# An encoder layer on eight cores: place of the norm table's load, and form of a root's seed

**Profiler page.** The page is one execution under the profiler, slowest core; times in us unless marked ns, Lnnn a source line. Parts: engine busy times, 40 slices in busy tenths (PEclk is TensorE's granted clock), DMA queues, the critical chain, the costliest instruction groups (busy, mean ns, idle before and its releaser), DMA issues.

```text
span 2839.4 us, 40084 instructions; the slowest of 8 cores (2828.3 to 2839.4 us)
## 1 busy us (share of the span) xinstructions
PE 2465.2 (87%) x12544; PEld 1000.3 (35%) x12544; DVE 1171.0 (41%) x2592; ACT 1039.2 (37%) x1962; POOL 189.8 (7%) x358
## 2 busy tenths in 40 slices
PE   5689899999899989678878999979998879998888
PEld 2244444444444444322233222433222333222333
DVE  2253536353535453621176223554233362332333
ACT  1111221212221211277723666235665135664211
POOL 1101010101010000000000000000000000000010
PEclk9899999999999999899989999989999999999989
DMA  9949494949384755461156320665311754312581
GB/s 194 177 106 189 107 191 119 184 126 159 85 150 103 140 109 104 95 129 30 32 110 112 60 45 23 146 121 91 56 30 58 139 107 86 53 23 82 104 135 51
DMA packets 71051, 295.45 MB, mean 104 GB/s; under 512 B 8000, under 2 KB 8256, under 8 KB 62912
## 3 DMA queue, kind: packets, MB, share of 16 engines
q0 software_dynamic: 50544, 219.31, 44.9%
q1 hardware_dynamic: 20304, 73.57, 7.4%
HBM read 491.16 MB, written 20.97 MB: 180 GB/s over the span
## 4 chain that ended last, share of the span: by engine, by line
PE 58%; DVE 14%; DMA 11%; issue 9%; ACT 6%; DVEq 1%; ACTq 0%; POOL 0%; SPq 0%; POOLq 0%
PE ps L310 22%; PE ps L329 8%; PE ps L450 6%; PE ps L415 5%; PE ps L437 4%; ACT mx L667 4%; DMA wun<-wu 3%; PE ps L440 3%; DMA xr<-xin 2%; PE ps L470 2%; DMA wun<-wg 2%; DVE xr L812 2%; ACT junk L574 2%; DVE nt L760 1%; DVE nt L762 1%
## 5 line engine op out<-in xcount | busy, mean ns | idle before, releaser
L310 PE MATMUL ps<-hT,wun 128*128 128x512 bf16 x4224 | 975.6, 383 | 90.2 <-DMA wun<-wg 24.4
L667 ACT ACTIVATE mx<-ps 128x512 bf16<-128x512 f32 x1056 | 572.6, 594 | 254.3 <-PE ps L417 248.1
L310 PEld LDWEIGHTS ps<-hT,wun 128*128 128x128 bf16 x4224 | 396.8, 98 | 625.6 <-issue 201.8
L329 PE MATMUL ps<-wd,AT 128*128 128x512 bf16 x2112 | 483.5, 380 | 12.7 <-DVE AT L799 12.1
L609 ACT ACTIVATE sg<-ps 128x512 f32<-128x512 f32 x198 | 117.3, 595 | 580.3 <-PE ps L310 580.3
L799 DVE TENSOR_TENSOR AT<-sg,ps 128x512 bf16<-128x512 f32 x198 | 135.3, 686 | 450.6 <-PE ps L310 384.2
L329 PEld LDWEIGHTS ps<-wd,AT 128*128 128x128 bf16 x2112 | 194.5, 98 | 281.9 <-issue 70.1
L415 PE MATMUL ps<-QO,KT 64*128 64x512 bf16 x512 | 196.3, 383 | 70.9 <-ACT mx L667 70.9
L437 PE MATMUL ps<-mx,V 128*64 128x512 bf16 x1024 | 208.5, 403 | 10.0 <-DVE fin L984 10.0
L574 ACT ACTIVATE junk<-ps 128x512 bf16<-128x512 f32 (+1 forms) x112 | 73.7, 658 | 371.0 <-PE ps L329 277.8
L450 PE MATMUL ps<-hM,wun 128*128 128x512 bf16 x768 | 194.3, 393 | 13.5 <-DVE fin L984 13.5
(11 more groups left out here) (127 smaller groups left out, 1902.1 us busy)
## 6 DMA issues: line engine op xcount, KB each, us to landing
wun<-wg POOLq DMA_DIRECT2D x132, 512.0 KB, 9.7
wun<-wu POOLq DMA_DIRECT2D x132, 512.0 KB, 10.5
xr<-xin SPq DMA_DIRECT2D x64, 512.0 KB, 6.7
wun<-w_bg POOLq DMA_DIRECT2D x24, 1024.0 KB, 8.8
wun<-w_pr POOLq DMA_DIRECT2D x24, 512.0 KB, 9.5
wd<-wd POOLq DMA_DIRECT2D x4, 2816.0 KB, 25.5
x1s<-xr SPq DMA_DIRECT2D x16, 512.0 KB, 2.6
xr<-x1s SPq DMA_DIRECT2D x16, 512.0 KB, 5.9
```

The costliest lines, as they stand in the source:

```text
L310: i = e.matmul(p[:, :], lhsT=weights(key, 8)[:, k, c * 128:(c + 1) * 128], rhs=hT[:, k, :], start=(k == 0), stop=(k == 7))
L329: i = e.matmul(bank("dn", t, b, a), lhsT=AT[:, j, b * 128:(b + 1) * 128], rhs=wd[:, j, a * 512:(a + 1) * 512], start=(j == 0), stop=(j == ...
L667: e.activation(out=mx[:, n % NP, a * 512:(a + 1) * 512], in_=bank("sc", tb, i, a), func=AF.Exp, scale=SC_M if kb is None else SC_A).then_i ...
```

**Old kernel.**

| | us |
|---|---|
| median of 3 runs | 2849.72 (2843.11 to 3029.4) |
| profiled execution, span of the slowest core | 2839.4 |
| its other cores | 2828.3 to 2836.7 |

**Reference program.**

```python
def rmsnorm(x, g):
    xf = x.astype(jnp.float32)
    y = xf * lax.rsqrt(jnp.mean(xf * xf, axis=-1, keepdims=True) + EPS)
    return (y * g.astype(jnp.float32)).astype(x.dtype)

def swiglu(h, w_gate, w_up, w_down):
    return (jax.nn.silu(h @ w_gate) * (h @ w_up)) @ w_down
...
    h = rmsnorm(x, ffn1_pre[l])
    x = x + 0.5 * rmsnorm(swiglu(h, ffn1_w_gate[l], ffn1_w_up[l], ffn1_w_down[l]), ffn1_post[l])
    h = rmsnorm(x, mix_pre[l])
    z = h @ w_in[l]
...
    x = x + rmsnorm(merged @ w_out[l], mix_post[l])
    h = rmsnorm(x, ffn2_pre[l])
    x = x + 0.5 * rmsnorm(swiglu(h, ffn2_w_gate[l], ffn2_w_up[l], ffn2_w_down[l]), ffn2_post[l])
```

**Patch.** The load of `cols` is issued by SyncE in front of the first four row blocks instead of behind them. In `newton` the seed MAGIC - (x >> 1), two integer operations of VectorE with a semaphore wait between them, becomes one operation, x * (-0.5) + MAGIC on the same bits; MAGIC is 1597463007.0. The rounds behind it are the same.

```diff
--- before.py
+++ after.py
@@ -750,10 +750,7 @@
                     e.tensor_scalar(out=x, in0=st[:, c:c + w], scalar1=EPS, scalar2=None, op0=ALU.add
                                     ).then_inc(s["nw"], T.up("nw", key, "x"))
                 e.wait_ge(s["nw"], T.at("nw", key, "x"))
-                e.tensor_scalar(out=yi, in0=xi, scalar1=1, scalar2=None, op0=ALU.logical_shift_right
-                                ).then_inc(s["nw"], T.up("nw", key, "s"))
-                e.wait_ge(s["nw"], T.at("nw", key, "s"))
-                e.tensor_scalar(out=yi, in0=yi, scalar1=-1.0, scalar2=MAGIC, op0=ALU.mult, op1=ALU.add
+                e.tensor_scalar(out=yi, in0=xi, scalar1=-0.5, scalar2=MAGIC, op0=ALU.mult, op1=ALU.add
                                 ).then_inc(s["nw"], T.up("nw", key, "m"))
                 for r in range(3):
                     e.wait_ge(s["nw"], T.at("nw", key, (r - 1, "y") if r else "m"))
@@ -1189,9 +1186,9 @@
                 e.dma_start(out=x1s[r0:r0 + 128, :], in_=xr[:, 2 + b % 2, :]
                             ).then_inc(s[f"x1st{b}"], T.up(f"x1st{b}", t, by=16))
 
+            e.dma_start(out=cols[:, :], in_=cols_d[:, :]).then_inc(s["cols"], T.up("cols", by=16))
             for b in range(4):
                 load_xn(0, b)
-            e.dma_start(out=cols[:, :], in_=cols_d[:, :]).then_inc(s["cols"], T.up("cols", by=16))
             for b in range(2):
                 e.dma_start(out=fin[b][:, :, :].rearrange("p a n -> p (a n)"), in_=mem[b * 128:(b + 1) * 128, :]
                             ).then_inc(s[f"mem{b}"], T.up(f"mem{b}", by=16))
```

**Outcome.** The edit saved 0.96% of the run time.

The changed kernel takes 2821.69 us (median of 4 runs) beside 2859.28 us for the kernel before (median of 4). The ratio of the times is 0.9904, with a 95% interval of 0.988 to 0.9927: about 27 us, 1.0% faster. Medians and ratio differ because a few runs, of either kernel, had one half of the chip at a lower clock; the ratio leaves them out.

The account below looks back on a forecast made before the run. First-stage gate and up products were taken as held by weight transfers, down products by TensorE with VectorE close behind. Start 3, tiles 10 and rest 2 us sum to 15, so 2849.7 - 15 = 2835 us, range 2820 to 2847.

Parts of the forecast that it names:

- The start: First tile: table first brings the first weight matmul to about 29 us, 9 to 10 earlier; full DMA engines leave 3.
- the table's issue: At the kernel's start: issuing the norm table's load first pushes the row loads back by about 0.6 us.
- The seed inside the tiles: First-stage down products: one operation less per root, at 0.27 us, saves 1.2 us in each of eight tiles, 10 us.
- the row behind it: Trace row cited for TensorE waiting on VectorE at a down product's end, 1.4 us in a wait on AT alone.
- The rest of the run: Projections and the last tile's closing chain: the shorter seed gives about 2 us.
- The danger named: Earlier start collides with weight and row loads; a late row block holds ScalarE and TensorE each tile: 2856 us, no separate chance.

**Why the sum came out at half of the gain.**

The forecast was 15 us of gain (2835 us) and the measured gain about 27 us (ratio 0.9904), of which the seed alone has nearly all: with only the seed changed the kernel took 0.992 of the time before (0.989 to 0.9949), and it had 23.7 of the 26.1 us in the mean span of the cores. **The main cause is that one small VectorE operation less per root shortens the line of work that TensorE waits for in both halves of each first-stage tile.** In the gate and up products of tiles 1 to 7 and the down products of tiles 0 to 6 TensorE waited 47.0 us for VectorE before and 30.8 us after (mean of the six cores whose record of these matmuls is complete); these 16.2 us are most of the 19.5 us by which those stretches became shorter. The mechanism was forecast for the down products only, and the size was not. The time of 2821.69 us lies just above the low end of the range, 2820, and it took some luck to lie inside it.

- *The start: direction right, both sizes too large.* The forecast had the first gate matmul at 29 us and 3 us of it kept. It came 6.4 us earlier (38.0 to 31.6 us, mean of cores), and 1.2 us was left at the first down product, less than the cores differ by. With the load of the table moved and the old seed, 0.0 was left there in the mean of six cores. The reason given, full DMA engines that have the same bytes to land, held on half of the cores: one late core's wait for weights was 7.1 us longer, while its wait for rows was 6.6 us shorter. In each pair of neighbouring cores one was 5 to 7.5 us ahead of the other there, so the average hides two outcomes. The slowest core sets the time, and in the profiled executions it was never one of those ahead.
- *The rows landed later, which the forecast missed.* It gave the table's issue as 0.6 us of delay for the rows. The second row block landed at 12.8 instead of 7.8 us (mean of eight cores), the fourth at 22.4 instead of 18.4. The first weight slab landed earlier, 11.3 instead of 12.8 us.
- *The seed inside the tiles: the term that was mis-sized.* The forecast took 1.2 us for each of eight tiles, 10 us, from one wait for VectorE of 1.4 us that it placed at the end of a down product. Timed on the trace from the first matmul of one kind to the first of the next, the seven down stretches of tiles 0 to 6 became 9.2 us shorter and the gates (a tile's gate and up products) of tiles 1 to 7 10.3 us: 19.5 us. The down part was about right, 2.5 us in the first tile and 1.1 in each of the others, but the row behind it was misread: that wait, for AT, comes some 10 us after the down product, among the gate and up products of the next tile. The wait at the end of the down product is for hT and is as long, 1.4 us; that the two agree is luck. The gates were counted as held up by the weight transfers, so that a root there was taken as free. That step failed: in the gates of tiles 1 to 7 the kernel before waited 32.5 us for VectorE, 14.9 for weights and 13.1 for ScalarE (mean of six cores), and with the change 24.6, 14.4 and 11.9 us. A DMA share of 1.00 in such a stretch says that the engines are busy, not that TensorE waits for them.
- *Which roots pay where.* With the new seed only in the 72 roots of the down products, the down stretches fell from 303.3 to 294.6 us, nearly the whole of the 294.1 that the full change gives, and TensorE's wait for the next tile's transposed rows (5.9 us in six tiles) vanished. TensorE's waits for VectorE fell by 12.8 of the 16.2 us, 4.7 of them in the gates. With it only in the 41 others, the down stretches stayed at 303.2 us, the gates fell by 9.0 us, and the waits for VectorE by 3.6 us. In the gates four roots and the backlog of the down product stand among VectorE's products of gate and up halves (AT), which TensorE waits for.
- *The rest of the run.* The forecast had 2 us there. It fell by 5.5 us with the full change and by 4.7 with the seed alone, but with the seed in one group of roots it moved by +0.8 and in the other by -1.4 us. Where these microseconds lie was not settled.
- *The danger named.* The transfers did collide at the start, as the way to 2856 us had it, but they took back at most about what the earlier start had given, and in the later tiles the waits for weights stayed as they were (14.9 and 14.4 us).

In all, 113 roots at a step of 0.27 us are 30.5 us of VectorE's time, and 23.7 us came through on the seed alone: 78% of the full price, where the forecast had allowed 12 of 30.5, or 39%. The Trainium skill, page "VectorE: DVE Perf Modes", section "The TRN2 errata — SBUF-src ops pay a fixed extra latency per instruction", says that small operations on SBUF carry a cost per instruction, whatever their size. The trace agrees: the seed's operation takes 154 ns on 128x1 and 181 ns on 128x32. So what counts in a root is how many operations it has, not how wide they are.

**What to carry to other kernels.**

Count a chain of small dependent operations on an engine that feeds TensorE at its start-to-start step times its length, and look for that engine's name in TensorE's waits of the whole stage before calling a stretch bound by transfers, however full the DMA engines are. Take such waits from several cores: on one core the wait for weights fell from 19.5 to 10.2 us with the change, which would have named the wrong cause, while the mean of six cores hardly moved and the waits for VectorE agreed within 0.4 us. Place a wait in its stretch by its time before you price the stretch with it. An earlier start can be worth nothing if the next wait is for bytes that already queue: add the start and the first such stretch, and compare the sum, core by core, for the slowest core is the one that counts.

**What the runs showed of the hardware.**

A table of 28 KB took 19.6 us to land when issued behind 2 MB of rows, and 2.1 us in front of them. Its place had a price: 0.45 us of later issue made the second row block land 5.0 us later and the fourth 4.0 us later, in the mean of eight cores, while the first weight slab landed 1.5 us earlier. The second row block was issued at 1.51 us with the table behind and at 1.98 with the table first, and the slab at 1.55 us in both. That the later rows fell behind the weight slab on the shared DMA engines is an inference from these times; no run moved the table to a place between the rows. The Trainium skill, page "DMA: Bandwidth & Descriptors", section "Issuing engines are not separate DMA queues", says that transfers started by different engines run on the same 16 DMA engines and interleave; the landings agree with it, as rows from SyncE and weights from GpSimd delay one another here.
